# A sixth weight buffer for the experts of a two-layer trunk, paid for with two gather buffers and the router's tile

### What does this kernel compute?

```python
def hier_moe(x, w_rg, b_rg, w_re, b_re, w_gate, w_up, w_down):
    g_prob = jax.nn.softmax((xt @ w_rg + b_rg).astype(jnp.float32), axis=-1)
    g_val, g_idx = lax.top_k(g_prob, 1)
    e_sel = ...                                  # logits of the 8 experts in that group
    e_val, e_idx = lax.top_k(e_sel, 2)
    e_w = jax.nn.softmax(e_val, axis=-1)
    ...
    for g in range(N_GROUPS):
        hg = jax.nn.silu(jnp.einsum('td,edf->tef', xt, w_gate[g])) * jnp.einsum('td,edf->tef', xt, w_up[g])
        y = y + jnp.einsum('tef,efd->td', hg * gates[:, g, :, None], w_down[g])
    return y.reshape(B, S, D)

for layer in range(DEPTH):
    x = x + mixer(rmsnorm(x, norm_mix[layer]))
    x = x + hier_moe(rmsnorm(x, norm_ffn[layer]), ...)
return rmsnorm(x, final_norm)
```

### What does the change do?

There are two gather buffers instead of four (`XB`), and `tok_now` has two columns. The third and fourth take 2048 floats of a partition; they and the 4096 floats of `hT`, which the router reads, make a sixth weight buffer (`late_gu`, `late_down`). The fifth buffer (`early_w`, formerly `last_w`) is loaded at the same point as before, but with position 2 instead of 31. The ring slots 2 and 3 are loaded at the same point as before, but with positions 6 and 7 instead of 2 and 3. Then, after the router's last tile, position 3 goes into the sixth buffer. From then on the ring goes on with positions 4, 5, 8, 9, ..., 31. The two extra buffers are used once in a layer. A gather for position p waits until the rows of p - 2 have been transposed, instead of p - 4; beside each scatter of position g the gather of g + 3 is issued, instead of g + 5. TensorE's first two rounds and its last one are written out, with a loop over the five between them; GpSimd's loop runs over seven rounds with one behind it. The overflow path is not taken with these inputs in either kernel.

```diff
-XB = 4
+XB = 2
 AHEAD = 1
...
-        last_w = part(9216, SLOT)
-        ov_w = last_w
+        early_w = part(9216, SLOT)
+        late_gu = hT.rearrange("p k s -> p (k s)")
+        late_down = part(XB * D, 2048)
+        ov_w = early_w
...
-            def load_last_expert(layer):
+            def load_early(layer):
                 if layer == 0:
                     sp.wait_ge(mlstm_merged, H)
                 else:
                     sp.wait_ge(mixer_used, N_MIX0 + KT)
-                load_matrices(layer, NE - 1, last_w, last_loaded)
+                load_matrices(layer, expert_at(0, 2), early_w[:, 0:4096], early_w[:, 4096:SLOT], early_loaded)
+
+            def load_late(layer):
+                sp.wait_ge(logits_done, 4 * (layer + 1))
+                load_matrices(layer, expert_at(0, 3), late_gu, late_down, late_loaded)
...
             def load_experts(layer):
                 base = NE * layer
-                def body(i, first, last):
-                    for b in range(RING - 1 if last else RING):
-                        if first:
-                            if b == 2:
-                                load_last_expert(layer)
-                            wait_slot_free(sp, EXPERT_USE[layer] + b)
-                            load_expert(layer, i, b)
-                        else:
-                            before = base + i * RING + b - RING + 1
-                            sp.wait_ge(gu_done, before)
-                            load_expert(layer, i, b, before)
-                expert_loop(sp, body)
+                for b in range(2):
+                    wait_slot_free(sp, EXPERT_USE[layer] + b)
+                    load_expert(layer, 0, b)
+                load_early(layer)
+                for b in range(2, RING):
+                    wait_slot_free(sp, EXPERT_USE[layer] + b)
+                    load_expert(layer, 1, b)
+                load_late(layer)
+
+                def load_next(i, b):
+                    before = base + i * RING + b - RING + 1
+                    sp.wait_ge(gu_done, before)
+                    load_expert(layer, i, b, before)
+
+                for b in range(2):
+                    load_next(1, b)
+                with sp.Fori(2, NE // RING) as i:
+                    for b in range(RING):
+                        load_next(i, b)
...
-                    pe.wait_ge(xg_loaded[b], rows_before + 16 * i + 16)
+                    pe.wait_ge(xg_loaded[b % XB], rows_before + 16 * every * i + 16 * (b // XB + 1))
                     if not (isinstance(g, int) and g == 0):
                         pe.wait_ge(xgT_ready, g)
-                    transpose_rows(xg[:, b, :], gT_done)
+                    transpose_rows(xg[:, b % XB, :], gT_done)
...
+                def extra(i, b):
+                    return isinstance(i, int) and i == 0 and b >= 2
                 def weights(i, b):
-                    return last_w if is_last(i, b) else ring[:, (EXPERT_USE[layer] + b) % RING, :]
+                    if extra(i, b):
+                        return (early_w[:, 0:4096], early_w[:, 4096:SLOT]) if b == 2 else (late_gu, late_down)
+                    slot = ring[:, (EXPERT_USE[layer] + b) % RING, :]
+                    return slot[:, 0:4096], slot[:, 4096:SLOT]
...
-                for b in range(AHEAD):
-                    gather_ahead(1, b)
+                for b in range(XB, XB + AHEAD):
+                    gather_ahead(0, b)
...
-                def body(i, rounds_left):
+                def body(i, last):
                     for b in range(RING):
-                        more, slot = divmod(b + AHEAD, RING)
-                        if more < rounds_left:
-                            gather_ahead(i + 1 + more, slot)
+                        more, slot = divmod(b + XB + AHEAD, RING)
+                        if not (last and more):
+                            gather_ahead(i + more, slot)
                         scatter_step(i, b)
```

More of the change, by code:

```diff
@@ L170, in build @@
         tok_now = sb("tok_now", [P, XB], I32)
-        pair_now = sb("pair_now", [P, XB], I32)
-        half_now = sb("half_now", [P, XB], I32)
+        pair_now = sb("pair_now", [P, RING], I32)
+        half_now = sb("half_now", [P, RING], I32)
         fence = sb("fence", [1, 2])
@@ L279, in build @@
         slot_loaded = [sem(f"slot_loaded_{s}") for s in range(RING)]
-        last_loaded = sem("last_loaded")
+        early_loaded = sem("early_loaded")
+        late_loaded = sem("late_loaded")
         mixer_used = sem("mixer_used")
@@ L381, in build @@
         out_stored = sem("out_stored")
-        dmas_of_use = [1] * N_MIX0 + [3] * (NE - 1) + [0] + [3] * KT + [1] * 2 + [3] * (NE - 1) + [0]
+        dmas_of_use = [1] * N_MIX0 + OF_EXPERTS + [3] * KT + [1] * 2 + OF_EXPERTS
         def loaded_value(use):
@@ L455, in load, with load_matrices @@
                 sp.dma_start(dst, src).then_inc(slot_loaded[use % RING], 16)
-            def load_matrices(layer, e, slot, loaded, down_free=None):
+            def load_matrices(layer, e, gate_up, down, loaded, down_free=None):
                 sl = bass.ds(e, 1)
-                sp.dma_start(slot[:, 0:2048], w_gate[layer][sl].rearrange(
+                sp.dma_start(gate_up[:, 0:2048], w_gate[layer][sl].rearrange(
                     "o (p k) f -> p (o k f)", k=KT)).then_inc(loaded, 16)
-                sp.dma_start(slot[:, 2048:4096], w_up[layer][sl].rearrange(
+                sp.dma_start(gate_up[:, 2048:4096], w_up[layer][sl].rearrange(
                     "o (p k) f -> p (o k f)", k=KT)).then_inc(loaded, 16)
@@ L465, in load_matrices @@
                     sp.wait_ge(down_done, down_free)
-                sp.dma_start(slot[:, 4096:6144].rearrange("p (k n) -> p k n", k=FT), w_down[layer][sl].rearrange(
+                sp.dma_start(down.rearrange("p (k n) -> p k n", k=FT), w_down[layer][sl].rearrange(
                     "o (k p) n -> p (o k) n", p=P)).then_inc(loaded, 16)
@@ L470, in load_expert @@
                 s = (EXPERT_USE[layer] + b) % RING
-                load_matrices(layer, expert_at(i, b), ring[:, s, :], slot_loaded[s], down_free)
-            def load_last_expert(layer):
+                load_matrices(layer, expert_at(i, b), ring[:, s, 0:4096], ring[:, s, 4096:SLOT], slot_loaded[s],
+                              down_free)
+            def load_early(layer):
                 if layer == 0:
@@ L680, in gate_up @@
             def gate_up(w, xt, bank, small, out_sem):
-                m = w[:, 0:4096].rearrange("p (g k f) -> p g k f", g=2, k=KT)
+                m = w.rearrange("p (g k f) -> p g k f", g=2, k=KT)
                 order = ([(f, k) for k in range(KT) for f in range(FT)] if small else
@@ L701, in down @@
             def down(w, ht, bank, small, out_sem):
-                m = w[:, 4096:6144].rearrange("p (k n) -> p k n", k=FT)
+                m = w.rearrange("p (k n) -> p k n", k=FT)
                 slots = SMALL if small else CAP
@@ L714, in experts @@
                 rows_before = 16 * (NE // XB) * layer
+                every = RING // XB
                 def turn(i, b):
                     g = base + i * RING + b
-                    pe.wait_ge(xg_loaded[b], rows_before + 16 * i + 16)
+                    pe.wait_ge(xg_loaded[b % XB], rows_before + 16 * every * i + 16 * (b // XB + 1))
                     if not (isinstance(g, int) and g == 0):
                         pe.wait_ge(xgT_ready, g)
-                    transpose_rows(xg[:, b, :], gT_done)
+                    transpose_rows(xg[:, b % XB, :], gT_done)
                 def tokens_of(i, b):
@@ L732, in sized @@
                         step(True)
-                def is_last(i, b):
-                    return isinstance(i, int) and i * RING + b == NE - 1
+                def extra(i, b):
+                    return isinstance(i, int) and i == 0 and b >= 2
                 def weights(i, b):
-                    return last_w if is_last(i, b) else ring[:, (EXPERT_USE[layer] + b) % RING, :]
+                    if extra(i, b):
+                        return (early_w[:, 0:4096], early_w[:, 4096:SLOT]) if b == 2 else (late_gu, late_down)
+                    slot = ring[:, (EXPERT_USE[layer] + b) % RING, :]
+                    return slot[:, 0:4096], slot[:, 4096:SLOT]
                 def gate_up_step(i, b, first):
@@ L743, in gate_up_step @@
                     count = tokens_of(i, b)
-                    if is_last(i, b):
-                        pe.wait_ge(last_loaded, 48 * (layer + 1))
+                    if extra(i, b):
+                        pe.wait_ge(early_loaded if b == 2 else late_loaded, 48 * (layer + 1))
                     else:
@@ L750, in gate_up_step @@
                         pe.wait_ge(hidT_ready, g - 1)
-                    sized(count, lambda small: gate_up(weights(i, b), xgT[:, b % 2], 2 + b % 2, small, gu_done))
+                    sized(count, lambda small: gate_up(weights(i, b)[0], xgT[:, b % 2], 2 + b % 2, small, gu_done))
```

(33 more changed lines are left out.)

### What does the profiler show before the change?

One profiled execution on the slowest core, in us unless ns is written; L12 is line 12 of the kernel. 1 busy time (PEld: TensorE's weight loads), 2 busy tenths in 40 slices (PEclk: granted clock), 3 DMA queues, 4 the chain that ended last, 5 costly groups with the idle time before them and its releaser, 6 DMA issues. The chain is left out here.

```text
span 1267.8 us, 17352 instructions
## 1 busy us (share of the span) xinstructions
PE 1047.6 (83%) x5929; PEld 710.3 (56%) x5930; DVE 451.9 (36%) x916; ACT 292.4 (23%) x483; POOL 241.6 (19%) x435
## 2 busy tenths in 40 slices
PE   2889989887796699999888299999967989789870
PEld 1789867764554455656544277775544545445430
DVE  3842366524335232222222734431362222222214
ACT  3413346553010121111113522200001211111111
POOL 2120220302100233222221100000003323222212
PEclk9999989888898799999999599999978999999985
DMA  8023302342215399999995713336154999999914
GB/s 220 2 67 100 97 4 67 133 159 107 86 47 218 132 403 401 408 393 408 376 382 155 238 50 100 117 122 250 43 216 161 382 402 394 397 408 381 372 72 199
DMA packets 101388, 274.77 MB, mean 217 GB/s; under 512 B 18570, under 2 KB 57610, under 8 KB 84940
## 3 DMA queue, kind: packets, MB, share of 16 engines
q1 hardware_dynamic: 87804, 252.19, 53.0%
q0 software_dynamic: 9856, 16.94, 3.9%
q10 hardware_dynamic: 3664, 4.76, 1.0%
HBM read 263.75 MB, written 25.03 MB: 228 GB/s over the span
## 5 line engine op out<-in xcount | busy, mean ns | idle before, releaser
L691 PE MATMUL ps<-ring,work 128*64 128x256 f32 (+1 forms) x1984 | 270.3, 402 | 50.6 <-DMA ring<-in_moe_w_down 39.5
L691 PEld LDWEIGHTS ps<-ring,work 128*64 128x64 f32 (+1 forms) x1984 | 172.6, 151 | 133.5 <-issue 74.2
L818 PE MATMUL ps<-hT_r,ring_r 128*128 128x512 f32 x512 | 169.1, 407 | 4.3 <-DVE work_r L1353 2.4
L1491 DVE TENSOR_TENSOR work<-work,ps 128x256 f32<-128x256 f32 x64 | 27.0, 421 | 326.3 <-ACT work L1077 326.3
L708 PE MATMUL ps<-ring,work 128*64 128x512 f32 (+1 forms) x496 | 131.6, 603 | 0.0
L818 PE MATMUL ps<-ring_r,hT_r 128*128 128x256 f32 x640 | 118.2, 287 | 3.9 <-DVE ring_r L1359 3.6
L818 PEld LDWEIGHTS ps<-hT_r,ring_r 128*128 128x128 f32 x512 | 99.8, 195 | 30.4 <-issue 4.8
L1955 POOL DMA_INDIRECT pair_rows<-work,half_now x57 | 58.1, 1019 | 263.4 <-issue 263.4
L1082 ACT ACTIVATE work<-ps 128x1024 f32<-128x1024 f32 x64 | 65.5, 1024 | 173.0 <-PE ps L708 170.5
L818 PEld LDWEIGHTS ps<-ring_r,hT_r 128*128 128x128 f32 x640 | 100.7, 194 | 4.5 <-issue 4.3
L818 PE MATMUL ps<-ring_r,x_sb_r 128*128 128x256 f32 x320 | 91.0, 284 | 0.0
(11 more groups left out here) (250 smaller groups left out, 1182.1 us busy)
## 6 DMA issues: line engine op xcount, KB each, us to landing
ring<-in_moe_w_gate SPq DMA_DIRECT2D x62, 1024.0 KB, 14.8
ring<-in_moe_w_up SPq DMA_DIRECT2D x62, 1024.0 KB, 18.3
ring<-in_moe_w_down SPq DMA_DIRECT2D x62, 1024.0 KB, 16.7
ring<-in_ab_w_in SPq DMA_DIRECT2D x14, 1024.0 KB, 8.3
ring<-in_c_w_in SPq DMA_DIRECT2D x24, 512.0 KB, 6.6
work<-pair_rows SPq DMA_DIRECT2D x8, 1024.0 KB, 8.0
x_sb<-in_x SPq DMA_DIRECT2D x8, 512.0 KB, 5.1
ring<-in_ab_w_out SPq DMA_DIRECT2D x2, 2048.0 KB, 9.9
```

Of the source, the lines that this page charges most:

```text
L691: mm = pe.matmul(o.rearrange("s (g f) -> s g f", g=2), xt[:, k, 0:SMALL if small else CAP], rhs, start=(k == 0), stop=(k == KT - 1))
L818: mm = pe.matmul(out, a, b, start=(k == 0 and n == 0), stop=(k == KT - 1 and n == 2))
L1491: dve.tensor_tensor(hid_v.rearrange("p (f c) -> p f c", f=FT), sil_v.rearrange("p (f c) -> p f c", f=FT), ps[:, bank, :].rearrange("p (f g ...
```

### What were the times without the change?

| what | before |
| --- | --- |
| time, median of 3 (lowest to highest) | 1267.89 us (1266.31 to 1268.67) |
| the profiled execution: its time, its span | 1269.53 us, 1267.8 us |
| TensorE busy, granted clock over the span | 1047.6 us (83%), 0.918 |
| expert stage of layer 0, of layer 1 | about 424 to 690 us, about 960 to 1220 us |
| TensorE waiting for expert weights, 420 to 700 us and 940 to 1225 us | 15.1 us in 6 waits, 24.4 us in 12 waits |
| layer 0: TensorE waiting for the first gathered rows | 6.3 us |
| layer 0: loads into ring slots 2 and 3 issued | 394.43 to 398.76 us |
| layer 0: gathers issued by GpSimd | 417.39, 420.41, 423.16, 426.03, 428.84, 432.72, 444.66, 451.17, 458.23 us, ... |
| layer 0: scatters issued by GpSimd | 441.69, 448.44, 455.25, 462.15 us, ... |

### Did it help?

The kernel now needs 1.6% more time.

The changed kernel takes 1287.29 us (1284.87 to 1291.42) against 1267.1 us of the kernel before in the same comparison: the ratio is 1.0159, with a 95% interval of 1.0143 to 1.0174. It is 20 us slower.

The account below looks back on a forecast made before the run. Weight loads were taken to bound the two expert stages, with DMA engines full. The sixth buffer's 5.5 us a layer, 11 for both, less 3.5 us for gathers, gave 1260.5 us, between 1252 and 1266.5 us.

Parts of the forecast that it names:

- The weight loads set the pace of the stages: Both expert stages: TensorE at full clock waits for weights, 15.1 us in this stage and 24.4 us in the other.
- Its 8.5 us for a load: First expert stage: 27 ring loads stand behind 460.5 us, the last down matrix at 657.4 us; about 8.5 us each.
- the 27 that it names: First expert stage: ring loads said to stand behind position 4's end at 460.5 us, last down matrix at 657.4 us.
- The sixth load fits into the empty stretch before the stage: Before the expert stage: the sixth buffer's load fits into the empty stretch from about 413 to 430 us.
- The sixth buffer brings 5.5 us in each layer, 11 us in all: Expert stages: 7 us earlier start, minus 8.5 us for one more load, plus 7 us less work behind the last.
- The head start: Weight stream: position 8's load starts near 460.5 us instead of about 467.5 us (an estimate), 7 us earlier.
- Position 4's gate and up products end near 460.5 us: First expert stage: gather issued at 458.2 us serves position 6, transposes after 466.9 us; most in time by 1.7 us.
- A gather lands after 6.9 us, at most 9.9: Gathers in the expert stages, now two positions later: most are in time by 1.7 us, some late by about one.
- I take off 3.5 us: Both stages: 3.5 us in all deducted for late gathers and the extra load overlapping each stage's first gather.
- The extra load overlaps the first gather of each stage: Start of each expert stage: the sixth buffer's load overlaps the first gather; counted within the 3.5 us in all.
- The strongest way to the other side: Unstalled steps: gathers 2 us late in most, loads late too; kernel ends at 1272 us; chance of slower 0.08.

### Why was the prediction wrong?

The main cause of the 20 us is that the gathers of the tokens' rows now come too late. With two gather buffers, each gather stands in GpSimd's queue behind the scatter of the position four before it (six before it in the kernel before), and that scatter waits for the result rows. TensorE waited for gathered rows 24 times beyond the first of each layer, 52.8 us in all, where it had waited 39.5 us for weights, and for no late rows. With only the gather half of the change in the kernel before (two buffers, that order, five weight buffers), the time rose by 13.1 us (ratio 1.0098). With the gather put ahead of the scatter in the changed kernel, and nothing else touched, it fell by 19 us, to 1267.85 us, and no gather was late any more. The Trainium skill, in "DMA: Bandwidth & Descriptors", section "Anatomy of one DMA — SWDGE (gpsimd) path", says that a DMA's wait on a semaphore takes place in the sequencer that issues it, before dispatch; this case agrees: the same gather was issued at 500.39 us behind the waiting scatter and at 493.48 us ahead of it.

The prediction, step by step:

- *The weight loads set the pace of the stages, and the DMA engines are full all through.* Right for the kernel before (39.5 us of waits for weights; DMA share 1.00 from 600 to 650 us). Its 8.5 us for a load holds with 23 loads, positions 8 to 30, between 460.47 and 657.36 us, 8.6 us each; the 27 that it names count from 429.72 us. In the changed kernel it no longer holds: rows set the pace, and no weight load ends a wait. The step took the limit of before for the limit of after.
- *The sixth load fits into the empty stretch before the stage.* Right: the DMA share from 410 to 420 us went from 0.33 to 0.93. The price of it comes below.
- *The sixth buffer brings 5.5 us in each layer, 11 us in all: the stream of loads starts 7 us earlier, has one load more ahead of it (8.5 us), and 7 us less work stands behind the last one.* Mis-sized. With both repairs (the gather ahead of the scatter, and the late load held back until the first rows had been transposed) the sixth buffer's worth was 6.4 us (1261.39 against 1267.83 us), by the queue's times of the profiled execution 5.3 us in layer 0 and 2.0 in layer 1. Five weight buffers with two gather buffers and the new gather order were not run, so a part of the 6.4 us may belong to that order. The head start rested on an estimate that does not add up: four loads of 8.5 us from 439 us on, less a third of the four, end at 461.7 us, less a third of one at 470.2 us, and 467.5 us is neither. With both repairs the gate matrix of position 8 was issued at 457.48 us, 3.0 us earlier than before, but its down matrix, which waits for position 4's down products, only at 467.07 us, and the DMA share from 465 to 470 us was 0.46 (before 1.02): the stream had a gap that the sum left out. And the end: in the kernel before, the last wait for weights of layer 0 ended at 660.88 us and the last down products began at 690.50 us; with both repairs they were 680.40 and 686.82 us. The work behind that wait shrank by 23 us, but the wait ended 19.5 us later, so the terms cannot be taken singly.

  Nor did the 6.4 us come as less waiting for weights: these waits were 39.5 us before and 40.6 us with both repairs. Between the two profiled executions the span fell by 5.5 us, 4.3 us of it TensorE's busy time (from 1047.6 to 1043.3 us), and the traces show where. In the kernel before, 8 of the 18 waits for weights were followed by gate and up products that took 1.6 to 2.8 us longer than the same products elsewhere, 14.6 us in all (after the wait that ended at 660.88 us 6.43 instead of 3.67 us, at a granted clock of 0.50 from 660 to 663 us); with both repairs it was 5 of 21, 1.5 to 2.7 us each, 9.4 us in all. Why fewer waits had slow products behind them was not settled.
- *Position 4's gate and up products end near 460.5 us, position 5's at 466.9 us; so a gather issued at 458.2 us, landing after 6.9 us, is in time by 1.7 us.* **This is the step that failed.** It read the end of TensorE's products from the time at which SyncE issues the next gate matrix. That time does not tell it: ahead of this gate matrix the queue holds the down matrix of the load before, which waits for the down products of one position less, and these come behind the gate and up products. TensorE's own timeline in the kernel before has position 5's gate and up end, and the next transposes begin, at 463.16 us, 3.7 us earlier:

```profile
459.55 3.67 PE L691 MATMUL ps<-ring,work 128*64 128x256 f32 x32
463.16 1.15 PE L677 MATMUL ps<-ident,work 128*128 128x128 f32 x8
464.24 1.94 PE L708 MATMUL ps<-ring,work 128*64 128x512 f32 x8
```

  So a gather had 4.9 us, not 8.6, from its issue until TensorE wanted the rows. The same sum with that number gives 465.1 against 463.2: late by 2 us, not early by 1.7. In the changed kernel the gather of this position 6 was issued at 460.52 us and wanted at 465.34 us, 4.8 us later; its rows could be transposed at 466.77 us, 1.4 us late.
- *A gather lands after 6.9 us, at most 9.9; some are late by about one; I take off 3.5 us for late gathers and the first gather.* Against that stand 13.1 us for the gather half alone. The late gathers were not alike. Seven of the 24 stood right behind the scatter of a position with more than 64 tokens. The transposes of their rows began 8.0 to 9.6 us after the issue, and TensorE waited 3.1 to 4.6 us for each, 25.7 us together, nearly half of the 52.8. The other 17 took 5.5 to 10.0 us, with a median of 6.6, and cost 27.1 us, 1.6 us each. The longer down products of such a position (3.60 instead of 1.94 us) are not the reason: from their end to the issue of the gather it was 5.3 us (position 11's gather), and 5.9 us behind the short ones (position 6's). Whether the larger scatter just ahead makes the gather slow was not tested. In two of the other 17 the gather itself was for more than 64 tokens; these took 8.8 and 10.0 us.
- *The extra load overlaps the first gather of each stage.* The mechanism was right, the size was too small. The wait for the first rows rose from 6.3 to 9.0 us and from 5.9 to 8.6 us, 5.4 us together; with the load held back until those rows had been transposed, the waits fell back to 6.3 and 6.0 us and the kernel took 1282.26 us instead of 1287.29. The Trainium skill, in "DMA: Bandwidth & Descriptors", section "Queues, rings and completion order", says that each DMA engine serves in turn the queues that have work for it; the 9.0 us with the load in flight, against 6.3 us without it, agree with that.
- *The strongest way to the other side: gathers stay late by 2 us in most unstalled steps, the steps slow down to the pace of the loads, and loads become late too; 1272 us.* Its first half happened in part: 24 of the 62 gathers beyond the first of each layer were late, by 2.2 us in the mean. Its second half did not: no load was late. It was priced at 4 us, and the change cost 20.

Why the halves together cost more than their sum: alone, the gather half cost 13 us, and the sixth buffer is worth 6 us where rows are on time (in layer 0, 5.3 us with two gather buffers and both repairs, 6.1 us with four gather buffers, the old order and 1 MB less to load). Together they cost 20, not 7. Two things account for it. With late rows TensorE never waits for weights, so a further weight buffer has nothing to save: the changed kernel with only its late load held back took 1.0119 of the time before, the gather half alone 1.0098, and the intervals overlap. And the late load costs 5 us at the first gathers. 52.8 us of late rows and 5.4 us at the first gathers, less 39.5 us of waits for weights, are 18.7 us, against 20.2 us between the medians and 16.3 us between the spans of the two profiled executions, from which the waits are read.

### What carries over to other kernels?

Before a buffer is taken from one stream for the good of another, lay the donor's deadline on the consumer's own records: when its engine really asks for the data, not when some queue behind it moves on. And look at what stands ahead of the producer in its own queue: here two buffers were enough, the loss was in a gather queued behind a scatter that waits, and one constant gave back 19 us. The worth of a prefetch is not only in the waits that it removes: here these stayed the same. A prefetch into an "idle" stretch is not free if a small transfer on the critical path has its place in that stretch.

### What did the runs show of the hardware?

A wait of TensorE costs more than its own length. In layer 1 of the changed kernel, after 3.21 us without work:

```profile
999.80 1.97 PE L692 MATMUL ps<-ident,work 128*128 128x128 f32 x8 [3.21 <-DMA work<-xn_rows,tok_now]
1001.70 3.68 PE L723 MATMUL ps<-work 128*64 128x512 f32 x8
...
1017.78 1.16 PE L692 MATMUL ps<-ident,work 128*128 128x128 f32 x8 [1.46 <-DMA work<-xn_rows,tok_now]
1018.87 1.94 PE L723 MATMUL ps<-ring,work 128*64 128x512 f32 x8
```

The eight transposes took 1.97 us and the eight down products 3.68 us, where after a wait of 1.46 us they took 1.16 and 1.94 us: 2.5 us lost again behind the longer wait. The granted clock was 1.00 (2.4 GHz) up to 998 us, 0.50 (1.2 GHz) from 1000 to 1006 us, and 1.00 again from 1006 us on. Not every wait of that length is followed by it (after 3.41 us, at 509.23 us, the transposes took 1.16 us, and the granted clock from 509 to 511 us was 1.00). Over the whole run the mean of a down product rose from 603 to 647 ns; the waits for weights had such slow products behind them too, so the mean of a gate or up product fell from 402 to 389 ns, and the sum of busy time stayed as it was (1047.6 and 1048.6 us).
